# A decoder step on one core: the gate product moves ahead of the scores in each attention step

### What is the reference?

```python
h = rmsnorm(x, W['norm1_g'][l])
u, v, o, ig, fg, q, kv, ng, ga, gb = split_cols(h @ W['w_in'][l])
...
def masked_softmax(s, mask):
    s = jnp.where(mask, s.astype(jnp.float32), NEG)
    p = jnp.exp(s - jnp.max(s, axis=-1, keepdims=True)) * mask
    return p / jnp.maximum(jnp.sum(p, axis=-1, keepdims=True), TINY)
# three branches (compressed, selected, window), each like this:
p_w = masked_softmax(jnp.einsum('bqgrd,bkgd->bgrqk', qr, kw) * scale, mask_w)
o_w = jnp.einsum('bgrqk,bkgd->bqgrd', p_w, vw)
...
merged = jax.nn.sigmoid(ga) * (h_a @ W['w_branch_a'][l]) + jax.nn.sigmoid(gb) * (h_b @ W['w_branch_b'][l])
x = x + merged.astype(x.dtype) @ W['w_out'][l]
```

### Which lines change?

Within each step the gate pieces are issued directly behind the turning, and the scores of step k + 3 behind them. Nothing else differs: the same instructions and waits, in another order on TensorE.

```diff
             for k in range(NSTEP):
                 (samp_turn if STEPS[k][0] is None else att_turn)(k)
+                for e, c in GATE_AT.get(k, []):
+                    gate_piece(e, c)
                 if k + 3 < NSTEP:
                     (samp_scores if STEPS[k + 3][0] is None else att_scores)(k + 3)
-                for e, c in GATE_AT.get(k, []):
-                    gate_piece(e, c)
                 (samp_out if STEPS[k][0] is None else att_out)(k)
```

### Where does the old version spend its time?

How to read it: one execution, slowest core, us unless ns; L and a number is a source line. 1 busy time by engine, 2 the same in 40 slices (tenths; PEclk the granted TensorE clock), 3 DMA queues, 4 the chain that set the end, 5 groups by cost and what they waited for, 6 DMA issues and landing times.

```text
span 1932.2 us, 34409 instructions
## 1 busy us (share of the span) xinstructions
PE 1870.4 (97%) x14314; PEld 1723.8 (89%) x14314; DVE 1012.4 (52%) x1760; ACT 667.5 (35%) x1301; POOL 111.8 (6%) x167
## 2 busy tenths in 40 slices
PE   8999899989999999999999998999999999999996
PEld 6888887679999999999988887776899999999996
DVE  7556756744464442444475566577445644334434
ACT  3523247752242221222234231677422322122221
POOL 0022230000000000000001122200000000000000
PEclk9999899999999999999999999999999999999998
DMA  6223471013322223222242235600233222222221
GB/s 221 85 79 105 143 237 62 12 51 111 106 88 88 88 88 103 88 88 88 66 169 69 83 125 169 203 23 12 81 111 101 84 89 89 88 88 90 90 82 47
DMA packets 52476, 187.77 MB, mean 97 GB/s; under 512 B 7138, under 2 KB 7170, under 8 KB 51746
## 3 DMA queue, kind: packets, MB, share of 16 engines
q1 hardware_dynamic: 40178, 142.74, 22.0%
q0 software_dynamic: 8624, 35.96, 5.8%
q10 hardware_dynamic: 3520, 6.87, 1.2%
HBM read 172.68 MB, written 17.00 MB: 98 GB/s over the span
## 4 chain that ended last, share of the span: by engine, by line
PE 89%; DVE 4%; ACT 3%; issue 2%; DMA 2%; POOLq 0%; POOL 0%; SPq 0%; DVEq 0%; ACTq 0%
PE ps L874 57%; PE ps L900 3%; PE ps L1157 2%; PE ps L1244 2%; PE ps L1138 2%; PE ps L1065 2%; PE ps L1286 2%; PE ps L1175 2%; PE ps L1067 2%; PE ps L1066 2%; PE ps L1288 1%; PE ps L1287 1%; PE ps L990 1%; PE ps L927 1%; DMA slab<-in_pages 1%
## 5 line engine op out<-in xcount | busy, mean ns | idle before, releaser
L874 PE MATMUL ps<-xh,late_w 128*128 128x272 f32 x3328 | 557.4, 288 | 1.8 <-ACT slab L1580 1.8
L1713 DVE TENSOR_TENSOR late_w<-ring,late_w 128x1024 fp32r<-128x1024 f32 x180 | 220.6, 1225 | 556.9 <-ACT late_w L1369 556.9
L874 PEld LDWEIGHTS ps<-xh,late_w 128*128 128x128 f32 x3328 | 469.9, 188 | 2.3 <-issue 2.1
L1369 ACT CAST late_w<-ring 128x1024 fp32r<-128x1024 f32 x180 | 188.6, 1048 | 632.6 <-PE ps L874 632.6
L874 PE MATMUL ps<-xl,late_w 128*128 128x272 f32 x1664 | 343.1, 288 | 0.0
L874 PEld LDWEIGHTS ps<-xl,late_w 128*128 128x128 f32 x1664 | 261.5, 189 | 0.0
L874 PE MATMUL ps<-ah,late_w 128*128 128x272 f32 x1408 | 234.7, 288 | 0.0
L874 PEld LDWEIGHTS ps<-ah,late_w 128*128 128x128 f32 x1408 | 198.7, 188 | 0.0
L874 PE MATMUL ps<-mh,late_w 128*128 128x272 f32 x576 | 98.7, 288 | 0.0
L1553 ACT ACTIVATE slab<-ps,stat 128x31 f32<-128x31 f32 (+5 forms) x204 | 84.1, 445 | 5.6 <-PE ps L1157 5.4
L1563 ACT ACTIVATE slab<-slab,stat 128x128 f32<-128x128 f32 (+4 forms) x140 | 69.1, 550 | 46.7 <-DVE stat L2023 46.4
(11 more groups left out here) (339 smaller groups left out, 3171.2 us busy)
## 6 DMA issues: line engine op xcount, KB each, us to landing
ring<-in_W SPq DMA_DIRECT2D x258, 512.0 KB, 3.5
slab<-in_pages POOLq DMA_DIRECT2D x64, 128.0 KB, 3.0
slab<-in_c POOLq DMA_DIRECT2D x8, 512.0 KB, 5.1
out_sC<-slab POOLq DMA_DIRECT2D x8, 512.0 KB, 4.5
slab<-in_win POOLq DMA_DIRECT2D x2, 2048.0 KB, 8.0
out_oldwin<-in_cwin POOLq DMA_DIRECT2D x2, 2016.0 KB, 15.0
slab<-spread_kept ACTq DMA_DIRECT2D x8, 288.0 KB, 3.7
xT<-in_xT SPq DMA_DIRECT2D x8, 272.0 KB, 6.4
```

The costliest lines, as they stand in the source:

```text
L874: mm = pe.matmul(out[:, a, :], w[:, k * P:(k + 1) * P], x[:, a * NHALF:(a + 1) * NHALF], start=start, stop=stop)
L1369: act.copy(hi, ring[:, u % RING, 0:hi.shape[1]]).then_inc(wh_ready, 1)
L1713: dve.tensor_tensor(lo, ring[:, u % RING, 0:hi.shape[1]], hi.bitcast(F32), ALU.subtract).then_inc(wl_ready, 1)
```

### How fast was the old version?

| | |
|---|---|
| median of three runs | 1933.77 us (1931.8 to 1933.99) |
| the profiled execution | 1933.83 us, its span 1932.2 us |
| TensorE matmuls busy | 1870.4 us (97%) |
| VectorE busy | 1012.4 us (52%) |
| ScalarE busy | 667.5 us (35%) |
| chain that ended last: TensorE, VectorE, ScalarE | 89%, 4%, 3% |

### What was expected?

TensorE was taken to bound most attention steps, a loop through VectorE and ScalarE a few; 5 us lost in two layers less 2 us back gave 1933.8 + 3 = 1936.8 us, range 1930.5 to 1944 us in 8 cases of 10.

### Did it help?

Run time stayed within half a per cent, up by 0.45%.

The kernel became slower: 1941.87 us (five runs, 1937.58 to 1944.28) against 1933.63 us before (five runs, 1931.8 to 1933.99), a ratio of 1.0045 with a 95% interval of 1.0034 to 1.0056, or 8.2 us.

The account below looks back on a forecast made before the run.

Parts of the forecast that it names:

- TensorE bounds most of the attention steps, but not all: Attention steps: TensorE sets the pace, except around 305 to 325 us, where the loop of scores, maximum, exponential and scaling does.
- The copying out of the gate halves loses nothing: Gate halves: the gap between one step's gate pieces and the next step's stays the same, so no loss.
- What could be won is 0.8 us of waiting ahead of the scores: TensorE's wait for an exponential ahead of the scores, filled by the gate: 0.8 us in both layers, almost nothing.
- Where the chain passes from the scores to VectorE's mask, the delay goes through in full: 1.7 and 0.9 us, 2.6 us per layer: At 304.45 and 352.87 us: 1.7 us lost with two gate pieces, 0.9 with one; 5 us in two layers.
- the first place: Chain passing from scores to VectorE's mask at 304.45 us; a step with two gate pieces was to lose 1.7 us.
- that of the second: Chain passing from scores to VectorE's mask at 352.87 us; a step with one gate piece was to lose 0.9 us.
- The gate halves finish earlier and ScalarE moves on sooner, 2 us back: Gate halves finish about 1 us earlier in their step, freeing ScalarE ahead of its scaling: 2 us taken off the loss.
- The strongest way to the other side: Earlier gate copies and weight splits on ScalarE shorten the loop about 1 us in several waiting steps; time near 1929 us.
- the sum itself: Whole kernel: 5 us lost in two layers, 2 us taken off, so 1933.8 + 3 = 1936.8 us.
- within 0.2%: Whole kernel: the time stays within 0.2% of the kernel before; chance 0.42.
- slower by over 0.2%: Whole kernel: the time rises by over 0.2% against the kernel before; chance 0.41.

### Why was the prediction right on the direction and short on the size?

**The main cause.** The kernel lost 8.2 us because a late copy lets TensorE stand still and its clock falls behind that. With the gate pieces (parts of the `ga` product) issued ahead of the next scores, the scores end later, and VectorE, which works in order, does its mask, its maximum, the split of the next gate weights and then its copy of the turned probabilities later too. At three steps of each layer TensorE's value product waits for that copy longer than before: 2.36 and 1.20 us, both behind such a split, and 1.24 us, one step ahead of a stall of 1.41 us that was there before; the three were 0.26, 0.29 and 0.29 us. In the profiled execution TensorE's granted clock falls to half for a few us behind these stalls. Two measurements show it. With VectorE's part of three splits moved one step later, the new order took 1926.61 us and the old one 1925.84 us: no loss clear of the noise is left. With dummy matmuls in three of the stalls per layer, which shortened no wait, the new order took 1934.32 us instead of 1942.74 us: 8.4 of the 10.3 us that it lost on that chip came back. In the two profiled executions 4.4 us of that lie in the prompt steps, where the step behind two filled stalls took 4.17 us at the full clock instead of 5.42 us at 0.69, while the stalled steps themselves kept their length. That part is the clock; the rest is not traced to a place.

**"TensorE bounds most of the attention steps, but not all": right.** With the new order in steps 6 to 22 alone the kernel took 1941.93 us, with the new order everywhere else 1933.14 us, against 1931.94 us before. In the rest of the steps the three steps of lead absorb most of the delay, as was forecast; waits of 0.2 to 0.6 us in three of them are made up for by steps that got shorter.

**"The copying out of the gate halves loses nothing": right.** The order is a cycle, and TensorE waited for such a copy for 0.2 us in the first layer's attention.

**"What could be won is 0.8 us of waiting ahead of the scores": too small.** That wait did fall to 0.2 us, but the steps that TensorE bounds also got shorter, one of them from 4.00 to 3.81 us between the same two turnings: the first gate matmul takes 0.33 us of the chain behind the scores and 0.13 us behind the turning. Over a layer's steps this makes about 5 us, and the sum asks for as much (in the second layer's steps 1 to 30 stalls of 5.2 us and clock of 6.6 us against 6.6 us measured). The rows show the gain per step; why the hand-over is quicker was not tried.

**"Where the chain passes from the scores to VectorE's mask, the delay goes through in full: 1.7 and 0.9 us, 2.6 us per layer": right in mechanism, short in size.** The stall of the first place grew by 2.10 us (0.26 to 2.36) and that of the second by 0.95 us. A third place was missed, the split behind step 11, where it grew by 0.91 us. With smaller ones, in steps 6, 15, 29 and 30, idle time grew by 5.2 to 5.7 us per layer, twice the 2.6 us.

**"The gate halves finish earlier and ScalarE moves on sooner, 2 us back": wrong.** ScalarE's wait for gate halves fell from 15.9 to 3.0 us in the first layer, but its wait for VectorE's weights, the next thing in its queue, rose from 23.2 to 39.6 us. An engine that was released earlier by one wait met the next. The strongest way to the other side, earlier splits that shorten the loop, failed for the same reason: ScalarE's cast for the split starts 6.70 us behind VectorE's mask, where it started 6.71 us behind it before.

**The step that failed** is the sum itself: "5 us in two layers, less 2, gives 1936.8 us" has no term for TensorE's clock. Where the clock fell behind a stall, the stall was paid a second time. In the second layer's steps 1 to 30 the granted clock was 0.95 instead of 1.00, about 6.6 us of full-clock time, more than the 5.2 us of added stalls there. The measured 1941.87 us lies in the range of 1930.5 to 1944 us because the range was wide, and not because it allowed for the clock; "within 0.2%" had 0.42 and "slower by over 0.2%" 0.41, so the chances named no winner. With three of the stalls filled, the new order lay 1.9 us above the kernel before, near the 3 us of the sum. That is partly luck, as the added stalls were twice what the sum has and the shorter steps, which it lacks, made up for most of them.

### What carries over to other kernels?

An order that delays an operand for a second engine was paid for here where that engine's queue is longest, not on average: look for the few steps where it has other work in the same queue, here above all the weight splits, and move that work before or along with the reorder. When TensorE has run without a break, reckon with the clock behind a new stall of one or two us as well as with its idle time, and read the granted clock of the stretch right behind it.

### What did the runs show of the hardware?

The clock's fall is not a fixed function of one stall. Before the change TensorE stood for 1.41 us until 360.63 us, and its granted clock was 1.00 in the 7.4 us that followed. With the new order in steps 0 to 5 and 23 to 37 alone, the same stall of 1.41 us, until 1311.08 us, was followed by 0.72 from 1312 to 1318 us. After the change stalls of 1.24 and 1.41 us, until 354.90 and 358.80 us, were followed by 4.7 us at 0.64. The Trainium skill, page "TensorE: Matmul & The Clock Gate", section "What's actually happening", says that the gate passes half or all of the clock by how busy TensorE has been lately; the trace agrees, with 0.57 in the 4 us behind the stall of step 13 and 1.00 in the 3 us after those.

The mean granted clock differs from one execution to the next, and the time goes with it. The five runs of the kernel after, by mean granted clock: 1937.58 us at 0.985, 1940.66 at 0.983, 1941.87 and 1942.86 at 0.981, 1944.28 at 0.98. Their spread is 6.7 us, that of the five runs of the kernel before 2.2 us. What decides whether the clock falls behind a given stall stays open here.
